# Half of a feed-forward down product by Strassen's seven products, with up and down of a chunk in turn

## The chip, the cores and the metric

The kernel runs on one core of a Trainium2 chip. The metric is the device time of one execution in microseconds (us), the median of several runs. The engines are TensorE (PE, matmul; PEld is its loading of weights), VectorE (DVE), ScalarE (ACT), GpSimd (POOL) and SyncE (SP), which issues the loads. Each runs its own program in order and waits on semaphores.

## The reference, cut to what matters

Two transformer-like blocks are applied to 256 tokens of 2048 features in float32. The part that is changed is the feed-forward of the first block:

```python
m = rms_norm(h, mlp_pre_gain)                 # 256 x 2048
z = square(relu(m @ w_up))                    # w_up 2048 x 8192
z = z @ w_down                                # w_down 8192 x 2048
h = h + rms_norm(z, mlp_post_gain)
```

All other products (the mixing block before it, and the pooling and attention layers behind it) stay as they are.

## The kernel before, in words

**Precision.** A float32 product is made out of three matmuls. Each operand is split into a high part (rounded to the type that TensorE reads, fp32r) and a low part (what the rounding left), and high x high, high x low and low x high are summed in PSUM.

**Units and slots.** All weights stream once, as units of 128 x 1024 values (512 KB). `loads` in the SP program (DMA issues, L434) fills four raw slots; a raw slot is free when VectorE has made the low part of the unit that lay there four units ago. `highs` on ScalarE (L890) rounds a raw unit to its high part; `lows` on VectorE (L1354) subtracts that from the raw unit. High and low parts lie in eight split slots, and ScalarE may round unit n + 8 only when TensorE has used unit n (`unit_used`). On both engines `freed(n)` is the step "unit n is used, so make unit n + 8"; `units_of(job)` does it for all units of a job. Everything else that the two engines do stands between these steps, in an order written out by hand.

**Jobs.** A narrow job computes 256 output features for 256 tokens (weights stationary, L559 and L562); a unit holds four of its 16 tiles. A wide job computes 512 output columns with the activations stationary (L645, L646, L647, the three matmuls of a tile and a token half, all with 512 columns); a unit holds two tiles. A job accumulates in a pair of the four PSUM banks `job_banks`; jobs take the two pairs in turn. `bank_free` makes TensorE wait, at the first matmul into a bank, until the job that had the bank before was read out (`job.before`, `job.freed`).

**Up and down.** The 8192 hidden features go in eight chunks of 1024 (`SUPERS`). In a chunk `up` has four narrow jobs of four units and `down` four wide jobs of four units (8 tiles deep). The order is up 0, up 1, down 0, up 2, down 1, ..., up 7, down 6, down 7. The hidden activations of two chunks lie in `act_b`, 8 tiles each.

**What is done with a job's result.** `take_up` follows an up job: ScalarE copies one half of the job's banks (`part`, L909), VectorE adds the other (`gather`, L1371), squares the positive part (L1644), ScalarE writes the high part into `act_b` (L917), VectorE the low part (L1378). `take_down` follows a down job: in chunk 0 ScalarE copies the banks, scaled by a per-token factor, into `wide_rows` (L1095); in the later chunks VectorE adds them there (`add_down`, L1656). Behind the last chunk come squares, gains (L1664), the norm and the transposes (L683) for the pooling layer. The last two down jobs run by token halves (`wide_by_half`), so that the first half's norm can begin early.

**GpSimd** makes powers of a mean (L1980) and seven products of a row with a gain (L1987), and is idle otherwise.

## Time and profile before

| | |
|---|---|
| median of 3 runs | 2027.05 us (2026.92 to 2027.28) |
| profiled execution | 2026.42 us, span 2024.6 us |
| TensorE busy | 2003.6 us, 99% of the span |
| VectorE busy | 1410.6 us, 70% |
| ScalarE busy | 1019.1 us, 50% |
| GpSimd busy | 18.8 us, 1% |
| granted TensorE clock, mean | 0.998 |

The span is the time between the first and the last instruction of the profiled execution; the rest of its time lies around it. An engine's busy time is the union of its instructions. A matmul's duration on the page is not what it adds to the time, since the next one starts before it ends. A busy share is a mean over stages; a stage is read from the timeline of the engines in it.

### The profile page before, as it was taken

The page shows a single profiled execution, that of the slowest core. Times are in us where ns is not written, and L with a number is a line of the kernel's source. Part 1 is how long each engine was busy: PE and PEld are TensorE (multiplying, and loading weights), DVE is VectorE, ACT ScalarE, POOL GpSimd, SP SyncE. Part 2 cuts the span into 40 slices and gives each one's busy share as a digit, 9 for nine tenths or more (in the row PEclk, how much of TensorE's full clock was granted, in tenths as well). Part 3 has the DMA queues.
Part 4 walks back from the last instruction along what each step waited for, and adds up shares of the span by engine and source line. Part 5 has one row for each costly group of instructions (what it writes and reads, how often), then busy time and mean ns, then how long its engine had stood idle before and what let it go on. Part 6 is the DMA issues. An engine that isn't in the chain of part 4 may idle for free.

```text
span 2024.6 us, 28165 instructions
## 1 busy us (share of the span) xinstructions
PE 2003.6 (99%) x11357; PEld 1755.5 (87%) x11357; DVE 1410.6 (70%) x1757; ACT 1019.1 (50%) x1389; POOL 18.8 (1%) x24
## 2 busy tenths in 40 slices
PE   8999999999999999999999999999999999999998
PEld 7999988888888888888888898888888888888887
DVE  6999967665556555565577866566577888888764
ACT  5767554654444444444455555455444545454543
POOL 0000002000000000000000000000000000000000
PEclk9999999999999999999999999999999999999999
DMA  8555564876656566665637565657566454545573
GB/s 268 187 186 170 183 224 136 267 226 187 198 185 199 188 188 197 184 197 187 195 94 236 182 216 184 198 178 237 181 196 184 152 163 156 167 157 177 172 264 105
DMA packets 305635, 382.17 MB, mean 189 GB/s; under 512 B 11673, under 2 KB 237241, under 8 KB 303968
## 3 DMA queue, kind: packets, MB, share of 16 engines
q1 hardware_dynamic: 305360, 380.30, 58.9%
q8 instruction: 90, 1.47, 0.3%
q14 instruction: 41, 0.34, 0.0%
q10 hardware_dynamic: 144, 0.07, 0.0%
HBM read 376.12 MB, written 4.19 MB: 188 GB/s over the span
## 4 chain that ended last, share of the span: by engine, by line
PE 98%; issue 1%; DVE 1%; DMA 0%; ACT 0%; POOL 0%; ACTq 0%; POOLq 0%; SPq 0%; DVEq 0%
PE job_banks L559 33%; PE job_banks L562 17%; PE job_banks L645 11%; PE job_banks L647 11%; PE job_banks L646 11%; PE job_banks L531 3%; PE job_banks L530 3%; PE job_banks L532 3%; PE aux_banks L825 2%; PE aux_banks L683 1%; PE aux_banks L531 0%; PE aux_banks L530 0%; PE aux_banks L532 0%; DMA scratch<-in_mix_pre_gain 0%; PE aux_banks L647 0%
## 5 line engine op out<-in xcount | busy, mean ns | idle before, releaser
L1354 DVE TENSOR_TENSOR weights_low<-raw_weights,weights_high 128x1024 fp32r<-128x1024 f32 x696 | 843.3, 1225 | 469.6 <-ACT weights_high L890 464.5
L890 ACT ACTIVATE weights_high<-raw_weights 128x1024 fp32r<-128x1024 f32 x696 | 728.5, 1057 | 596.8 <-PE job_banks L647 246.4
L559 PE MATMUL job_banks<-act_a,weights_high 128*128 128x512 f32 (+1 forms) x1992 | 590.5, 382 | 2.3 <-DVE act_a L1378 2.2
L562 PEld LDWEIGHTS job_banks<-act_a,weights_low 128*128 128x128 f32 x1880 | 348.4, 188 | 76.3
L562 PE MATMUL job_banks<-act_a,weights_low 128*128 128x256 f32 (+1 forms) x1880 | 368.8, 278 | 0.0
L559 PE MATMUL job_banks<-act_b,weights_high 128*128 128x512 f32 x1024 | 327.0, 401 | 0.0
L559 PEld LDWEIGHTS job_banks<-act_a,weights_high 128*128 128x128 f32 x1992 | 302.2, 190 | 3.8 <-issue 2.8
L645 PE MATMUL job_banks<-weights_high,act_b 128*128 128x512 f32 x736 | 287.3, 390 | 0.0
L647 PE MATMUL job_banks<-weights_high,act_b 128*128 128x512 f32 x736 | 286.4, 389 | 0.0
L646 PE MATMUL job_banks<-weights_low,act_b 128*128 128x512 f32 x736 | 286.4, 389 | 0.0
L562 PEld LDWEIGHTS job_banks<-act_b,weights_low 128*128 128x128 f32 x1024 | 192.3, 188 | 45.3
L562 PE MATMUL job_banks<-act_b,weights_low 128*128 128x256 f32 x1024 | 201.8, 278 | 0.0
L647 PEld LDWEIGHTS job_banks<-weights_high,act_b 128*128 128x128 f32 x736 | 138.1, 188 | 28.9
L530 PE MATMUL job_banks<-act_a,weights_high 128*128 128x256 f32 x576 | 163.2, 283 | 0.0
L531 PE MATMUL job_banks<-act_a,weights_high 128*128 128x256 f32 x576 | 163.0, 283 | 0.0
L532 PE MATMUL job_banks<-act_a,weights_low 128*128 128x256 f32 x576 | 163.0, 283 | 0.0
L646 PEld LDWEIGHTS job_banks<-weights_low,act_b 128*128 128x128 f32 x736 | 138.2, 188 | 28.3
L645 PEld LDWEIGHTS job_banks<-weights_high,act_b 128*128 128x128 f32 x736 | 138.1, 188 | 28.0
L559 PEld LDWEIGHTS job_banks<-act_b,weights_high 128*128 128x128 f32 x1024 | 157.3, 189 | 0.8
L531 PEld LDWEIGHTS job_banks<-act_a,weights_high 128*128 128x128 f32 x576 | 110.6, 192 | 0.0
L530 PEld LDWEIGHTS job_banks<-act_a,weights_high 128*128 128x128 f32 x576 | 110.6, 192 | 0.0
L532 PEld LDWEIGHTS job_banks<-act_a,weights_low 128*128 128x128 f32 x576 | 110.6, 192 | 0.0
(156 smaller groups left out, 1700.2 us busy)
## 6 DMA issues: line engine op xcount, KB each, us to landing
raw_weights<-in_w_up SPq DMA_DIRECT2D x128, 512.0 KB, 3.8
raw_weights<-in_w_down SPq DMA_DIRECT2D x128, 512.0 KB, 4.3
raw_weights<-in_w_in_b SPq DMA_DIRECT2D x128, 512.0 KB, 4.2
raw_weights<-in_w_in SPq DMA_DIRECT2D x80, 512.0 KB, 3.8
raw_weights<-in_w_in_a SPq DMA_DIRECT2D x64, 512.0 KB, 4.6
raw_weights<-in_w_out SPq DMA_DIRECT2D x32, 512.0 KB, 4.7
raw_weights<-in_w_out_a SPq DMA_DIRECT2D x32, 512.0 KB, 4.2
raw_weights<-in_w_v SPq DMA_DIRECT2D x32, 512.0 KB, 4.4
```

Of the source, the lines that this page charges most:

```text
L530: e.matmul(o[:, f, :], wh[:, k, cols], xh, start=kt == 0 and f == 0, stop=False)
L531: e.matmul(o[:, f, :], wh[:, k, cols], xl, start=False, stop=False)
L532: made = e.matmul(o[:, f, :], wl[:, k, cols], xh, start=False, stop=kt == job.tiles - 1 and f == 1)
L559: made = e.matmul(o_both, wh[:, k, f * P:(f + 1) * P], rhs, start=opens, stop=False)
L562: made = e.matmul(o[:, 0, low_toks], wl[:, k, f * P:(f + 1) * P], x[:, first + kt, 0, low_toks], start=False, stop=kt == job.tiles - 1)
L645: e.matmul(o, xh, wh[:, k, :], start=opens and kt == 0, stop=False)
L646: e.matmul(o, xh, wl[:, k, :], start=False, stop=False)
L647: made = e.matmul(o, xl, wh[:, k, :], start=False, stop=closes and kt == job.tiles - 1)
L683: made = e.transpose(aux[:, c, i * P:(i + 1) * P], n[:, k * P:(k + 1) * P], ident[:, :])
L825: made = e.matmul(scores_of(half)[:, g, :], q[:, g, half * P:(half + 1) * P], key_t[:, head, 0:(half + 1) * P], start=True, stop=True)
L890: e.activation(high[:, s, :], raw[:, r, :], ACT.Copy).then_inc(*high_done.inc(n))
L1354: e.tensor_tensor(low[:, s, :], raw[:, r, :], high[:, s, :].bitcast(F32), ALU.subtract).then_inc(*low_done.inc(n))
```

## The change

For the column blocks 0 to 511 and 512 to 1023 of down (half of it) a `Sevenfold` job replaces two wide jobs. It takes two neighbouring feature tiles, the two token halves and the two column blocks as a 2 x 2 by 2 x 2 product, and forms seven products where there were eight. Four of them accumulate in the banks of `aux` over all eight chunks; three accumulate in job banks within a chunk, in both banks of the job's pair and in the first bank of the other pair, and are added to three sums in `wide_rows` when the chunk's job ends. Behind the last chunk the four output blocks are put together.

The operands of the seven products need sums and differences. Those of the weights are made by VectorE from the two raw units of a pair of tiles (`mix_weights`), into one buffer `mixed`. Those of the hidden activations are made by GpSimd (`sums_over_tokens`), and then split into high and low parts by ScalarE and VectorE (`split_sums`). A pair of tiles gives four units in the order OWN, CORNER, OUTER, INNER (two, one, two and two products; CORNER has 512 columns); the last pair has INNER, OUTER, OWN, CORNER. Down of a chunk now follows up of the same chunk directly. The per-token factor is applied once, at the end, instead of at each add. The upper half of `act_b` holds the token sums; the buffer for descriptors of software DMA is made smaller.

```diff
+OWN, CORNER, OUTER, INNER = "own", "corner", "outer", "inner"
+PAIR_ORDER = (OWN, CORNER, OUTER, INNER)
+LAST_PAIR_ORDER = (INNER, OUTER, OWN, CORNER)
...
+class Sevenfold:
+    def __init__(self, weight, first_tile, tiles, c0):
+        self.tiles, self.wide, self.direct = tiles, True, False
+        self.raws, self.kinds = [], []
+        self.pairs = tiles // 2
+        for j in range(self.pairs):
+            k = first_tile + 2 * j
+            for c in (c0, c0 + WIDE):
+                rows = weight[k * P:(k + 2) * P, c:c + WIDE]
+                self.raws.append((rows.rearrange("(k p) n -> p k n", p=P), 2))
+            order = PAIR_ORDER if j < self.pairs - 1 else LAST_PAIR_ORDER
+            self.kinds += [(kind, 2 * j) for kind in order]
...
-        down = [wide_jobs(w_down, s * Z_TILES, Z_TILES) for s in range(SUPERS)]
+        seven = [Sevenfold(w_down, s * Z_TILES, Z_TILES, 0) for s in range(SUPERS)]
+        down = [wide_jobs(w_down, s * Z_TILES, Z_TILES)[2:] for s in range(SUPERS)]
...
-        order = mix_b + mix_a + begun + ended + proj + up[0]
-        for s in range(1, SUPERS):
-            order += up[s] + down[s - 1]
-        order += down[-1] + pool_u + [j for _, _, j in gates_and_groups] + proj_a
+        order = mix_b + mix_a + begun + ended + proj
+        for s in range(SUPERS):
+            order += up[s] + [seven[s]] + down[s]
+        order += pool_u + [j for _, _, j in gates_and_groups] + proj_a
...
+            if job in seven:
+                banks_of.append(2 * (1 - job.pair))
+                in_bank[4], in_bank[5] = (job, 3), (job, 4)
...
+        for s, job in enumerate(seven):
+            job.freed = [(taken if s else kept, (job.id, part)) for part in range(3)]
...
+        def parts_ended_by(job, n):
+            return {(INNER, 2 * job.pairs - 2): (2,), (OUTER, 2 * job.pairs - 2): (0, 1)}.get(job.kinds[n - job.at], ())
...
-                while issued <= min(upto, total - 1):
+                while issued < len(raws) and read_from[issued] <= upto:
...
-                    if n >= RAW_SLOTS:
-                        e.wait_ge(*low_done.at(n - RAW_SLOTS))
+                    if r >= RAW_SLOTS:
+                        e.wait_ge(*low_done.at(read_until[r - RAW_SLOTS]))
...
+            def sevenfold(job, s):
+                for u, (kind, r) in enumerate(job.kinds):
+                    n, k = job.at + u, r
+                    slot = n % SPLIT_SLOTS
+                    e.wait_ge(*low_done.at(n))
+                    terms = {OWN: ((0, k, 0, aux[:, 0, :], None), (1, k + 1, 0, aux[:, 1, :], None)),
+                             CORNER: ((0, Z_TILES + k + 1, 1, aux[:, 2, :], None),),
+                             OUTER: ((0, Z_TILES + k, 0, banks[:, 2 * job.pair, :], 0),
+                                     (1, Z_TILES + k + 1, 0, banks[:, 2 * job.pair + 1, :], 1)),
+                             INNER: ((0, Z_TILES + k, 1, banks[:, 2 * (1 - job.pair), :], 2),
+                                     (1, k + 1, 1, aux[:, 3, :], None))}[kind]
+                    for place, tile, half, o, part in terms:
+                        if part is not None and r == 0:
+                            bank_free(job, part)
...
+                        e.matmul(o, xh, high[:, slot, cols], start=opens, stop=False)
+                        e.matmul(o, xh, low[:, slot, cols], start=False, stop=False)
+                        made = e.matmul(o, xl, high[:, slot, cols], start=False, stop=closes)
+                    made.then_inc(*unit_used.inc(n))
...
+                    if kind in (OUTER, INNER):
+                        e.wait_ge(*weights_mixed.at((kind, r)))
...
+            def units_after_up(s, c, job):
+                for n in range(job.at, job.last + 1):
+                    freed(n)
+                    if n == job.at + 1:
+                        split_sums(s, c)
...
+            def take_seven(s):
+                job = seven[s]
+                for n in range(job.at, job.last + 1):
+                    freed(n)
+                    if n == job.at + 1:
+                        split_sums(s, len(up[s]) - 1)
+                    for part in parts_ended_by(job, n) if s == 0 else ():
+                        bank, dst = sums_of_seven(job)[part]
+                        e.wait_ge(*unit_used.at(n))
+                        e.activation(dst, banks[:, bank, :], ACT.Copy).then_inc(*kept.inc((job.id, part)))
...
+            def mix_weights(r):
...
+                e.wait_ge(*raw_ready[a].at(r))
+                e.wait_ge(*raw_ready[b].at(r + 1))
+                e.tensor_tensor(outer, raw[:, b, :].rearrange("p (a n) -> p a n", a=2), raw[:, a:b + 1, 0:WIDE],
+                                ALU.subtract).then_inc(*weights_mixed.inc((OUTER, r)))
+                e.wait_ge(*weights_mixed.at((OUTER, r)))
+                e.tensor_tensor(inner[:, 0, :], lower_right, outer[:, 0, :], ALU.subtract).then_inc(
+                    *weights_mixed.inc(("half", r)))
+                e.wait_ge(*weights_mixed.at(("half", r)))
+                e.tensor_tensor(inner[:, 1, :], inner[:, 0, :], lower_left, ALU.subtract).then_inc(
+                    *weights_mixed.inc((INNER, r)))
...
+                    if r + 1 in read_from and read_from[r] == read_from[r + 1] == n:
+                        e.wait_ge(*low_done.at(n - 1))
+                        mix_weights(r)
...
+            def combine_seven(job):
...
+            def take_seven(s):
+                job = seven[s]
+                for n in range(job.at, job.last + 1):
+                    freed(n)
+                    if n == job.at + 1:
+                        split_sums(s, len(up[s]) - 1)
+                    for part in parts_ended_by(job, n) if s else ():
+                        bank, dst = sums_of_seven(job)[part]
+                        e.wait_ge(*unit_used.at(n))
+                        signal_before, event = seven[s - 1].freed[part]
+                        e.wait_ge(*signal_before.at(event))
+                        e.tensor_tensor(dst, dst, banks[:, bank, :], ALU.add).then_inc(*taken.inc((job.id, part)))
+                if s == SUPERS - 1:
+                    combine_seven(job)
+                    for half, c in ((1, 1), (0, 1), (1, 0), (0, 0)):
+                        scale_down(s, c, half)
...
+            def sums_over_tokens(s, c, z):
...
+                e.tensor_tensor(s1, x21, x22, ALU.add).then_inc(*sums_made.inc(("first", s, c)))
+                e.tensor_tensor(s3, x11, x21, ALU.subtract).then_inc(*sums_made.inc(("third", s, c)))
+                e.wait_ge(*sums_made.at(("first", s, c)))
+                e.tensor_tensor(s2, s1, x11, ALU.subtract).then_inc(*sums_made.inc(("second", s, c)))
+                e.wait_ge(*sums_made.at(("second", s, c)))
+                e.tensor_tensor(s4, x12, s2, ALU.subtract).then_inc(*sums_made.inc((s, c)))
...
-    nc = bacc.Bacc("TRN2", target_bir_lowering=False, num_devices=1)
+    nc = bacc.Bacc("TRN2", target_bir_lowering=False, num_devices=1, dynamic_dma_scratch_size=1024)
```

The first `take_seven` is ScalarE's, the second VectorE's; `mix_weights` and the lines behind it are VectorE's, `sums_over_tokens` is GpSimd's.

## Rows read from the trace of the kernel before

**Rows 1.** The page: busy time by engine, and the chain that ended last.
```profile
PE 2003.6 (99%) x11357; PEld 1755.5 (87%) x11357; DVE 1410.6 (70%) x1757; ACT 1019.1 (50%) x1389; POOL 18.8 (1%) x24
...
PE 98%; issue 1%; DVE 1%; DMA 0%; ACT 0%; POOL 0%; ACTq 0%; POOLq 0%; SPq 0%; DVEq 0%
```

**Rows 2.** Waits, whole span: who waited for whom; us in total, times, longest.
```profile
DVE weights_low L1354 <- ACT weights_high L890: 464.5, 374, 5.2
```

**Rows 3.** Timeline of TensorE: start us, us, instruction; xN is N merged.
```profile
354.76 0.63 PE L559 MATMUL job_banks<-act_a,weights_high 128*128 128x512 f32 x2
...
570.70 0.63 PE L559 MATMUL job_banks<-act_a,weights_high 128*128 128x512 f32 x2
...
608.32 0.63 PE L559 MATMUL job_banks<-act_a,weights_high 128*128 128x512 f32 x2
...
609.02 0.40 PE L645 MATMUL job_banks<-weights_high,act_b 128*128 128x512 f32 x1
...
652.55 0.61 PE L559 MATMUL job_banks<-act_a,weights_high 128*128 128x512 f32 x2
```

**Rows 4.** Groups by line and form: busy us, mean ns | idle before, releaser.
```profile
L1354 DVE TENSOR_TENSOR weights_low<-raw_weights,weights_high 128x1024 fp32r<-128x1024 f32 x696 | 843.3, 1225 | 469.6 <-ACT weights_high L890 464.5
...
L1378 DVE TENSOR_TENSOR act_b<-value,act_b 128x512 fp32r<-128x512 f32 x32 | 22.2, 694 | 25.0 <-ACT act_b L917 25.0
...
L890 ACT ACTIVATE weights_high<-raw_weights 128x1024 fp32r<-128x1024 f32 x696 | 728.5, 1057 | 596.8 <-PE job_banks L647 246.4
```

**Rows 5.** Timeline of VectorE behind an up job, twice (the second cut).
```profile
588.08 1.23 DVE L1354 TENSOR_TENSOR weights_low<-raw_weights,weights_high 128x1024 fp32r<-128x1024 f32 x1 [1.56 <-ACT weights_high L890]
589.22 0.68 DVE L1371 TENSOR_TENSOR value<-job_banks,partial 128x512 f32<-128x512 f32 x1
589.94 0.69 DVE L1644 SCALAR_TENSOR_TENSOR value<-value 128x512 f32<-128x512 f32 x1
591.40 0.69 DVE L1378 TENSOR_TENSOR act_b<-value,act_b 128x512 fp32r<-128x512 f32 x1 [0.77 <-ACT act_b L917]
...
610.37 1.22 DVE L1354 TENSOR_TENSOR weights_low<-raw_weights,weights_high 128x1024 fp32r<-128x1024 f32 x1 [1.56 <-ACT weights_high L890]
```

**Rows 6.** Loads: count, KB each, median us from issue to landing.
```profile
raw_weights<-in_w_down SPq DMA_DIRECT2D x128, 512.0 KB, 4.3
```

**Rows 7.** GpSimd: a group, a line (ns min/median/max), timeline; VectorE beside it.
```profile
L1980 POOL TENSOR_TENSOR rstd<-sumsq,minus_half 128x1 f32<-128x1 f32 x12 | 6.6, 548 | 1996.8 <-DVE sumsq L1386 1996.8
...
L1987 POOL TENSOR_TENSOR wide_rows<-resid,scratch x7: 1281/1728/2262, 329.5 to 347.3; 128x512 f32<-128x512 f32 x7
...
329.55 7.29 POOL L1987 TENSOR_TENSOR wide_rows<-resid,scratch 128x512 f32<-128x512 f32 x4 [1.04 <-DVE resid L1613]
...
333.39 2.31 DVE L1354 TENSOR_TENSOR weights_low<-raw_weights,weights_high 128x1024 fp32r<-128x1024 f32 x1
```

**Rows 8.** TensorE behind its idle time; windows (us, busy by engine, PEclk, DMA, GB/s).
```profile
1055.51 1.84 PE L559 MATMUL job_banks<-act_a,weights_high 128*128 128x256 f32 x8 [2.21 <-DVE act_a L1378]
...
1056.00:1057.00 1.00, 1.00 (x7) 1.00 (x5) 0.94 (x2) 0.00 (x0) 0.33 (x1) 0.50 0.00 0
...
1058.00:1059.00 1.00, 1.00 (x7) 1.00 (x6) 1.00 (x2) 0.60 (x1) 0.00 (x0) 0.50 0.07 16
1059.00:1060.00 1.00, 1.00 (x10) 1.00 (x10) 1.00 (x3) 0.60 (x1) 0.00 (x0) 0.92 0.00 0
```

**Rows 9.** Timeline of ScalarE: copies of an up job's part, two of them.
```profile
395.39 0.58 ACT L909 ACTIVATE partial<-job_banks 128x512 f32<-128x512 f32 x1
...
610.24 0.58 ACT L909 ACTIVATE partial<-job_banks 128x512 f32<-128x512 f32 x1
```

**Rows 10.** Timeline of VectorE: the last add of a down job.
```profile
1049.60 0.75 DVE L1656 SCALAR_TENSOR_TENSOR wide_rows<-job_banks,inverse_mean_square,wide_rows 128x512 f32<-128x512 f32 x1
```

**Rows 11.** Windows: one down stage (us, busy of PE, PEld, DVE, ACT, POOL).
```profile
609.02:652.56 43.54, 43.54 (x195) 36.05 (x194) 25.41 (x25) 17.97 (x18) 0.00 (x0) 1.00 0.64 198
```

More of the change, by code:

```diff
@@ L136, in __init__ @@
             self.units.append((rows.rearrange("(k p) n -> p k n", p=P), self.per_unit))
+        self.raws = self.units
+        self.kinds = [(OWN, u) for u in range(len(self.units))]
         self.count = len(self.units)
         self.direct = False
+        self.id = self.at = self.last = self.pair = self.bank = self.before = self.freed = None
+class Sevenfold:
[10 more added lines that the diff above has]
+            self.kinds += [(kind, 2 * j) for kind in order]
+        self.count = len(self.kinds)
         self.id = self.at = self.last = self.pair = self.bank = self.before = self.freed = None
@@ L307, in build @@
             banks_of = [2 * job.pair, 2 * job.pair + 1]
+            if job in seven:
+                banks_of.append(2 * (1 - job.pair))
+                in_bank[4], in_bank[5] = (job, 3), (job, 4)
             if job.direct:
@@ L1124, in scalar @@
-            after = down[s][2].at + SPLIT_SLOTS
+                    square_down(c, half)
+            def units_after_up(s, c, job):
[14 more added lines that the diff above has]
+                if s == SUPERS - 1:
+                    e.wait_ge(*unit_used.at(job.last))
+                    e.wait_ge(*x_low.at(("z_sums", s, len(up[s]) - 1)))
+                    e.activation(value[:, 0, :], aux[:, 1, :], ACT.Copy).then_inc(*kept.inc("second product"))
+                    e.wait_ge(*inv_square_made.at(1))
+                    for half, c in ((1, 1), (0, 1), (1, 0), (0, 0)):
+                        e.wait_ge(*combined.at((half, c)))
+                        square_down(c, half)
@@ new lines, in scalar @@
+            highs(after + 6)
+            for s in range(SUPERS):
+                for c, job in enumerate(up[s]):
+                    if s == 0 and c == 0:
+                        take_up(s, c, proj[-1].last)
+                        units_of(job)
+                        continue
+                    if c:
+                        units_after_up(s, c - 1, job)
+                    else:
+                        units_of(job)
+                    take_up(s, c, down[s - 1][-1].last if s else proj[-1].last)
+                    if s == 0 and c in (1, 2):
+                        sums_of_squares("up", c - 1)
+                take_seven(s)
+                if s < SUPERS - 1:
+                    for c in (2, 3):
+                        units_of(down[s][c - 2])
+                        take_down(s, c, 0)
+                        take_down(s, c, 1)
@@ L1125, in scalar @@
+            s = SUPERS - 1
+            after = down[s][0].at + SPLIT_SLOTS
             take_down(s, 2, 0)
@@ new lines, in units_after_up, with factors_of_up @@
+            def units_after_up(s, c, job):
+                for n in range(job.at, job.last + 1):
+                    freed(n)
+                    if n == job.at + 1:
+                        split_sums(s, c)
+            def factors_of_up(half):
+                mean_squares("up", half, ("up", half, 3))
+                e.wait_ge(*mean_square.at(("up", half)))
+                e.reciprocal(inv_square[:, half:half + 1], sumsq[:, half, 7:8]).then_inc(
+                    *inv_square_made.inc(("plain", half)))
+                e.wait_ge(*inv_square_made.at(("plain", half)))
+                e.tensor_scalar(inv_root[:, half:half + 1], inv_square[:, half:half + 1], ROOT, None,
+                                ALU.mult).then_inc(*inv_square_made.inc(half))
@@ new lines, in vector @@
+            lows(after + 6)
+            for s in range(SUPERS):
+                for c, job in enumerate(up[s]):
+                    if s == 0 and c == 0:
+                        take_up(s, c)
+                        units_of(job)
+                        continue
+                    if c:
+                        units_after_up(s, c - 1, job)
+                    else:
+                        units_of(job)
+                    take_up(s, c)
+                    if s == 0 and c in (2, 3):
+                        factors_of_up(c - 2)
+                take_seven(s)
+                if s < SUPERS - 1:
+                    for c in (2, 3):
+                        units_of(down[s][c - 2])
+                        take_down(s, c, 0)
+                        take_down(s, c, 1)
@@ L1697, in vector @@
+            s = SUPERS - 1
+            after = down[s][0].at + SPLIT_SLOTS
             take_down(s, 2, 0)
@@ L1988, in gpsimd @@
                                         ALU.mult).then_inc(*row_gained.inc(("up", half, c)))
+                if (name, half) == (("up", "post"), 1):
+                    for s in range(SUPERS):
+                        for c, job in enumerate(up[s]):
+                            sums_over_tokens(s, c, value_of(job))
         for program in (sync, tensor, scalar, vector, gpsimd):
```

198 lines of the change are left out of this document (118 added, 80 removed).

## Prediction

> **What bounds the kernel now.** I read the page first: TensorE is busy 2003.6 of 2024.6 us and is 98% of the chain that ended last [rows 1]. So what counts is how many matmuls there are and whether their operands are late. The wait list says who paces whom: VectorE's longest wait, 464.5 us, is for ScalarE's rounding of the weights [rows 2], and that rounding needs a split slot that TensorE has given back. In most stages, then, VectorE has time over. TensorE's timeline gives the rate: a down stage runs from 609.02 to 652.55, 192 matmuls in 43.53 us or 0.2267 us each; the tiles of an up job start 0.697 apart (54 steps from 570.70 to 608.32), so a job of 16 tiles takes 11.15 us and four take 44.6 [rows 3]. The duration of one matmul on the page is longer than that spacing because matmuls overlap; the spacing is the price. The profiled execution took 2026.42 us, 0.03% under the median of 2027.05; the sum below is made against it.
>
> **What is removed.** For a pair of feature tiles and two column blocks, before issues 24 matmuls and after 21. With four pairs in each of eight chunks that is 96 matmuls, 96 x 0.2267 = 21.8 us, or 2.72 us a chunk. Half of a chunk's down takes 96 x 0.2267 = 21.76 us before and 84 x 0.2267 = 19.04 us after, if nothing is late.
>
> **What is added.** VectorE gets three subtractions of weights per pair (1024, 512 and 512 columns), low parts for 12 full and 4 half units a chunk where there were 8 full ones, and one split of token sums per up job; its adds out of PSUM go from 8 to 7. The nearest rows: 1.23 us for 1024 columns, 0.69 for 512 [rows 4]; back to back they start 1.14 and 0.72 apart [rows 5]. A mix is 1.23 + 0.69 + 0.69 and two dependences, 2.65 us. Over a whole chunk VectorE has some 74 us of work (36 full and 4 half low parts, 4 mixes, 4 takes of an up job, 4 splits, 7 adds) for 85 us of TensorE, which would fit. But a third of it falls into 19 us, and the eight split slots hold only two pairs, 9.5 us. So I follow VectorE's queue, which runs in program order.
>
> **The queue, t = 0 where the seven products start.** Units 0 to 15 are the sevenfold job's, those from 16 the plain down jobs'. Unit n + 8 can be rounded only when unit n is used. At t = 0 the low part of unit 7 is next. It starts at 1.35 (609.02 to 610.37), the gather of the last up job 1.14 later, its product 0.72 after that and the low part of z 1.46 later again [rows 3, 5]; VectorE is free at 5.4. Then: mix of pair 2 to 8.0; low parts 8 and 9 to 9.8; split of the sums to 10.4; low parts 10 and 11 to 12.7; mix of pair 3 to 15.4. The last pair opens with the INNER operand, the mix's last result, so ScalarE rounds it only then, 1.06 us [rows 4], and low part 12 ends at 17.8. TensorE wanted it at 14.3. Low parts 13 to 17 end at 23.0. Unit 18's raw slot is the one that unit 14's low part gave back at 20.1; a load lands 4.3 us after its issue [rows 6] and is rounded in 1.06, so low part 18 ends at 26.7, 19 at 27.9, 20 at 29.0. Only behind low part 20 does VectorE's program add the third product to its sum (0.69): 29.7. The first plain down job writes the bank of that product and waits for that add. It starts at 29.7, where TensorE, even after its wait for unit 12, was ready near 22.6. The next stage starts **7.9 us later a chunk than before** (29.7 - 21.76), not 2.7 earlier. The floor, with no gap for the load or for ScalarE, is 1.35 + 24.6 us of VectorE's own instructions = 26.0, still 4.2 us later a chunk. Behind that add nothing is late: in the plain down jobs VectorE has 1.5 us over per unit of 2.72 us and catches up.
>
> **GpSimd.** It forms the token sums, four 128x128 operations per up job, while VectorE works. No row shows this shape. A 128x512 one took 1.28 to 2.26 us and a 128x1 power 0.55 [rows 7]; so one takes between 0.32 (a quarter of 1.28) and 0.97 (a quarter of the way from 0.55 to 2.26), and I take 0.65 between them, 2.6 us per up job. While GpSimd ran four of them from 329.55, a VectorE low part took 2.31 us instead of 1.23 [rows 4, 7]: half speed. Less the 0.77 us in which VectorE waits anyway, an up job costs VectorE 1.0 us (0 to 1.6). In the up jobs with a mix VectorE then has 11.2 us of work in 11.15, so 0.1 is carried over; in the sevenfold stretch 1.0 lies on the path. The Trainium skill, GPSIMD Engine Reference, section Architecture, gives a floor of about 2.5 cycles an element for two inputs; by it, an estimate, a 128x128 operation would take 0.27 us, VectorE would lose some 0.2 us per up job and the sum would be 6 us less, but no row here shows that shape.
>
> **The clock.** TensorE's idle time of 2.21 us up to 1055.51 was followed by a granted clock of 0.50 (1.2 GHz) until about 1059, some 3.3 us, and then full speed again [rows 8]. After the change TensorE is idle some 7 us in each chunk; the same 3.3 us at half speed cost 1.65 us (0 if the clock stays up; 3.3 if it falls a second time on the path). I take 1.65.
>
> **First and last chunk.** In chunk 0 ScalarE copies the products, behind its rounding of unit 20 but not behind VectorE's low part 20: 28.1 instead of 29.7. But the kernel enters late there: the last up job of chunk 0 ends at 354.76 + 3 x 11.15 = 388.2, and its part is copied at 395.39, 7.2 us later, against 1.2 usually (609.02 to 610.24) [rows 3, 9]. Today the split slots cover those 6 us; after the change the gather frees the bank of the third product 3.4 us into the sevenfold job. Another 9 us of mixes, sums and contention fall into the same up jobs, of which idle time may hide half, so I put 10 us (6 to 15). At the end the recombination is 7 operations on 128x512 and four scalings, 11 x 0.7 = 8 us, in front of the adds of the last two jobs; I let the stage that followed the last add at 1049.60 [rows 10] start 4 us later (0 to 8).
>
> **At no cost.** The loads are the same eight of 512 KB a chunk. The constants that SP issues behind chunk 1's up loads go out some 65 us later, long before the pooling stage reads them. The z split's wait for the previous down is over before the up job ends. ScalarE gets 9 us more a chunk; in a down stage it is busy 18.0 of 43.5 us [rows 11]. Without these covers each would cost its own length.
>
> **Sum.** Chunks 1 to 7: 29.7 + 1.1 + 1.65 = 32.4, less 21.76, is 10.6 each, 74.5. Chunk 0: 28.1 + 1.0 + 1.65 + 10 - 21.76 = 19. End: 4. Together +97.5, so 2026.4 + 97.5 = 2124.
>
> **Rivals.** (1) VectorE keeps up, the bound stays TensorE and the 21.8 us come: 2005. It decides at one point: VectorE must finish the third product's add by 19.04, that is do 24.6 us of instructions in 17.7. For it: VectorE is idle 18 of 43.5 us in a down stage [rows 11]. Against it: program order and the slot rule keep it from working ahead. 5%. (2) VectorE bounds the stretch, but neither GpSimd nor the clock costs and loads may come early: 4.2 to 7.9 us a chunk with 6 to 15 for the ends, 2062 to 2097: 25%. (3) The delays feed each other: contention at its upper end and carried from up job to up job, the clock low twice a chunk, 14 us a chunk and 25 for the ends, 2150 to 2175: 14%. (4) It does less than it says; the matmul count speaks against it, and only a chance balance gives no change: 2%. The forecast, 2097 to 2150, has the other 54%.
>
> The range 2075 to 2155 holds the forecast and most of (2), some 8 in 10. About 0.2% is what a measurement of this kernel can tell from no change. Faster 0.05, same 0.02, slower 0.93.
>
> **What would show it.** In the trace after: gaps of TensorE at the last pair of each sevenfold job (about 3 us) and in front of the first plain down job (about 7), the latter released by VectorE's add of the third product; VectorE busy almost without a gap in those 30 us; low parts near 2 us while GpSimd adds; a granted clock below 1 behind each gap; a chunk period near 98 us against 88.1 (44.6 + 43.5). A period of 85.4 without gaps would show the queue argument wrong; a gap at another place, that the order of VectorE's work is misread.

## The result, and the profile after

The changed kernel takes **2121.56 us** (median of 5 runs, 2119.96 to 2122.44) beside 2026.92 us before (5 runs on the same chip): a ratio of 1.0467, 95% interval 1.0455 to 1.0479. The profiled execution has a span of 2119.5 us, 94.9 more than before, and a mean granted clock of 0.979. The forecast was slower, 2124 us, range 2075 to 2155.

The page of the changed kernel, busy time by engine and the chain that ended last:

```profile
PE 2021.8 (95%) x11261; PEld 1755.9 (83%) x11261; DVE 1568.7 (74%) x1951; ACT 1085.1 (51%) x1485; POOL 114.7 (5%) x152
...
PE 83%; DVE 8%; DMA 3%; issue 2%; ACT 2%; SPq 0%; POOL 0%; ACTq 0%; POOLq 0%; DVEq 0%
```

Against [rows 1] TensorE has 96 instructions fewer, as counted, and yet 18 us more busy time: it ran at a lower clock. Its share of the chain fell from 98% to 83%; of these 15 points 7 went to VectorE, 3 to DMA, 2 to ScalarE and 1 to issue (the rest is rounding). The work left TensorE and the end of the kernel followed other engines. The waits of TensorE in the same trace (us in total, times, longest) name the places:

```profile
PE job_banks L709 <- DVE wide_rows L1855: 39.2, 7, 7.1
PE job_banks L733 <- DVE weights_low L1503: 24.6, 8, 3.2
PE job_banks L709 <- ACT wide_rows L1221: 7.0, 1, 7.0
PE job_banks L733 <- DVE value L1520: 4.3, 1, 4.3
```

L709 is the first matmul of a plain down job, L733 one of the seven products, L1855 VectorE's add of a product to its sum, L1221 ScalarE's copy of it in chunk 0. None of these waits was there before. In the timeline of TensorE (the idle time before an instruction and its releaser in brackets) they look like this:

```profile
388.27 0.40 PE L733 MATMUL aux_banks<-weights_high,act_b 128*128 128x512 f32 x1
...
396.16 0.72 PE L733 MATMUL job_banks<-weights_high,act_b 128*128 128x512 f32 x1 [4.30 <-DVE value L1520]
...
423.47 0.80 PE L709 MATMUL job_banks<-weights_high,act_b 128*128 128x512 f32 x1 [7.02 <-ACT wide_rows L1221]
...
689.45 0.40 PE L733 MATMUL aux_banks<-weights_high,act_b 128*128 128x512 f32 x1
...
707.59 0.80 PE L733 MATMUL job_banks<-weights_high,act_b 128*128 128x512 f32 x1 [3.16 <-DVE weights_low L1503]
...
720.93 0.79 PE L709 MATMUL job_banks<-weights_high,act_b 128*128 128x512 f32 x1 [5.45 <-DVE wide_rows L1855]
...
1119.48 0.52 PE L709 MATMUL job_banks<-weights_high,act_b 128*128 128x512 f32 x1 [4.50 <-DVE wide_rows L1855]
```

The seven products of chunk 3 start at 689.45; the last pair opens 18.14 us later, after a gap of 3.16, and the plain job 31.48 us later, after one of 5.45. From the plain job of chunk 0 (423.47) to that of chunk 7 (1119.48) there are seven chunks of 99.43 us, where before a chunk took 88.1 (prediction, from [rows 3]): 11.3 us more each. In these chunks the plain job starts 30.4 to 31.7 us behind the seven products and 31.2 in the mean. What VectorE did in those 31 us:

```profile
694.13 0.74 DVE L1527 TENSOR_TENSOR act_b<-value,act_b 128x512 fp32r<-128x512 f32 x1 [0.77 <-ACT act_b L1012]
694.79 1.48 DVE L1484 TENSOR_TENSOR mixed_weights<-raw_weights 128x1024 f32<-128x1024 f32 x1
696.31 0.83 DVE L1487 TENSOR_TENSOR mixed_weights<-raw_weights,mixed_weights 128x512 f32<-128x512 f32 x1
...
704.49 0.69 DVE L1490 TENSOR_TENSOR mixed_weights<-mixed_weights,raw_weights 128x512 f32<-128x512 f32 x1
706.31 2.36 DVE L1503 TENSOR_TENSOR weights_low<-mixed_weights,weights_high 128x1024 fp32r<-128x1024 f32 x2 [1.12 <-ACT weights_high L985]
708.59 4.09 DVE L1503 TENSOR_TENSOR weights_low<-raw_weights,weights_high 128x1024 fp32r<-128x1024 f32 x4
715.01 2.53 DVE L1503 TENSOR_TENSOR weights_low<-raw_weights,weights_high 128x1024 fp32r<-128x1024 f32 x2 [2.34 <-ACT weights_high L985]
719.05 1.23 DVE L1503 TENSOR_TENSOR weights_low<-raw_weights,weights_high 128x1024 fp32r<-128x1024 f32 x1 [1.51 <-ACT weights_high L985]
720.20 0.68 DVE L1855 TENSOR_TENSOR wide_rows<-wide_rows,job_banks 128x512 f32<-128x512 f32 x1
...
1145.38 0.68 DVE L1810 TENSOR_TENSOR wide_rows<-wide_rows,job_banks 128x512 f32<-128x512 f32 x1
```

Low parts 12 and 13 start at 706.31, 14 to 17 at 708.59, 18 and 19 at 715.01, 20 at 719.05, and only behind them stands the add, at 720.20; TensorE starts 0.05 us after its end. The last line is the last add of a down job, 25.9 us after the plain job's start at 1119.48. ScalarE's timeline shows why low part 12 and units 18 to 20 come late:

```profile
705.22 2.00 ACT L985 ACTIVATE weights_high<-mixed_weights 128x1024 fp32r<-128x1024 f32 x2 [6.06 <-DVE mixed_weights L1490]
...
713.92 1.06 ACT L985 ACTIVATE weights_high<-raw_weights 128x1024 fp32r<-128x1024 f32 x1 [3.33 <-DMA raw_weights<-in_w_down]
...
717.97 1.06 ACT L985 ACTIVATE weights_high<-raw_weights 128x1024 fp32r<-128x1024 f32 x1 [1.68 <-DMA raw_weights<-in_w_down]
```

It stood idle for 6.06 us until VectorE's mix was there, and later for loads, whose raw slots VectorE gives back. The clock beside it, in windows (us; busy of PE, PEld, DVE, ACT and POOL; granted clock; DMA share; GB/s):

```profile
707.60:710.00 2.40, 2.40 (x6) 1.92 (x7) 2.40 (x3) 2.40 (x4) 0.00 (x0) 0.50 0.00 0
710.00:714.00 4.00, 4.00 (x12) 3.12 (x11) 2.67 (x3) 0.67 (x2) 0.00 (x0) 0.54 0.73 210
...
720.90:722.00 1.10, 1.07 (x3) 0.88 (x4) 1.10 (x2) 0.74 (x1) 0.00 (x0) 0.50 0.71 221
722.00:723.00 1.00, 1.00 (x4) 0.81 (x3) 1.00 (x3) 0.60 (x1) 0.00 (x0) 0.50 0.83 264
723.00:724.00 1.00, 1.00 (x4) 0.77 (x3) 1.00 (x2) 0.46 (x1) 0.00 (x0) 0.55 0.69 212
```

The clock is at half (1.2 GHz) behind both gaps, for some 6 us behind the first and nearly 3 behind the second. What that costs shows in the two plain jobs of a chunk: 21.76 us before, 23.3 to 24.8 in chunks 0 to 6 here (720.93 to 744.20 in chunk 3), 23.66 in the mean. Last, the timeline of GpSimd, the four token sums of one up job, and below them the fourth sum of an up job of chunk 0, where VectorE was idle beside it:

```profile
693.44 0.46 POOL L2181 TENSOR_TENSOR token_sums<-value 128x128 f32<-128x128 f32 x1 [7.99 <-DVE value L1798]
693.86 0.47 POOL L2182 TENSOR_TENSOR token_sums<-value 128x128 f32<-128x128 f32 x1
694.27 0.92 POOL L2184 TENSOR_TENSOR token_sums<-token_sums,value 128x128 f32<-128x128 f32 x1
695.27 1.32 POOL L2186 TENSOR_TENSOR token_sums<-value,token_sums 128x128 f32<-128x128 f32 x1
```

```profile
376.44 0.46 POOL L2186 TENSOR_TENSOR token_sums<-value,token_sums 128x128 f32<-128x128 f32 x1
```

### The profile page after: what moved, and what is told of

It reads as the page before. It is cut to its first block, busy times and chain, and to the rows that moved or that the text cites. A ratio compares the mean times of both kernels' runs of the same rounds, so it can differ in the third digit from the quotient of the medians.

```text
span 2119.5 us, 28539 instructions
## 1 busy us (share of the span) xinstructions
PE 2021.8 (95%) x11261; PEld 1755.9 (83%) x11261; DVE 1568.7 (74%) x1951; ACT 1085.1 (51%) x1485; POOL 114.7 (5%) x152
## 4 chain that ended last, share of the span: by engine, by line
PE 83%; DVE 8%; DMA 3%; issue 2%; ACT 2%; SPq 0%; POOL 0%; ACTq 0%; POOLq 0%; DVEq 0%
PE job_banks L623 30%; PE job_banks L626 15%; PE job_banks L709 8%; PE job_banks L710 8%; PE job_banks L711 8%; DVE weights_low L1503 4%; PE job_banks L595 3%; PE job_banks L596 3%; PE job_banks L594 3%; DMA raw_weights<-in_w_down 3%; PE aux_banks L914 1%; ACT weights_high L985 1%; DVE mixed_weights L1484 1%; DVE mixed_weights L1487 1%; DVE mixed_weights L1490 1%
## 5 line engine op out<-in xcount | busy, mean ns | idle before, releaser
L1503 DVE TENSOR_TENSOR weights_low<-raw_weights,weights_high 128x1024 fp32r<-128x1024 f32 (+1 forms) x696 | 822.0, 1201 | 389.9 <-ACT weights_high L985 385.9
L985 ACT ACTIVATE weights_high<-raw_weights 128x1024 fp32r<-128x1024 f32 (+1 forms) x696 | 711.0, 1036 | 523.6 <-PE job_banks L626 178.5
L709 PE MATMUL job_banks<-weights_high,act_b 128*128 128x512 f32 x480 | 194.7, 406 | 46.2 <-DVE wide_rows L1855 39.2
L626 PEld LDWEIGHTS job_banks<-act_b,weights_low 128*128 128x128 f32 x1024 | 192.3, 188 | 45.2
L710 PE MATMUL job_banks<-weights_low,act_b 128*128 128x512 f32 x480 | 192.4, 401 | 0.0
L711 PE MATMUL job_banks<-weights_high,act_b 128*128 128x512 f32 x480 | 191.8, 400 | 0.0
L709 PEld LDWEIGHTS job_banks<-weights_high,act_b 128*128 128x128 f32 x480 | 93.6, 195 | 69.1 <-DVE wide_rows L1855 42.2
L711 PEld LDWEIGHTS job_banks<-weights_high,act_b 128*128 128x128 f32 x480 | 93.5, 195 | 20.4
L710 PEld LDWEIGHTS job_banks<-weights_low,act_b 128*128 128x128 f32 x480 | 93.7, 195 | 19.3
```

The source lines that it names most:

```text
L626: made = e.matmul(o[:, 0, low_toks], wl[:, k, f * P:(f + 1) * P], x[:, first + kt, 0, low_toks], start=False, stop=kt == job.tiles - 1)
L709: e.matmul(o, xh, wh[:, k, :], start=opens and kt == 0, stop=False)
L710: e.matmul(o, xh, wl[:, k, :], start=False, stop=False)
L711: made = e.matmul(o, xl, wh[:, k, :], start=False, stop=closes and kt == job.tiles - 1)
L985: e.activation(high[:, s, 0:width], source_of(n), ACT.Copy).then_inc(*high_done.inc(n))
L1503: e.tensor_tensor(low[:, s, 0:width], source_of(n), high[:, s, 0:width].bitcast(F32), ALU.subtract).then_inc(*low_done.inc(n))
```

## The experiments

Each ratio is against the kernel before on the same chip (2026.2 to 2026.9 us in all of them, so that times of different runs can be set side by side to about 1 us). Edits are to the changed kernel unless another is named, and the diffs show their main lines.

**1. The add brought forward in VectorE's program.** The third product's add follows low part 17 (the step for unit 9) instead of low part 20; it still waits for the unit that ends the product.

```diff
-return {(INNER, 2 * job.pairs - 2): (2,), (OUTER, 2 * job.pairs - 2): (0, 1)}.get(job.kinds[n - job.at], ())
+return {9: ((2, job.at + 12),), 13: ((0, job.at + 13), (1, job.at + 13))}.get(n - job.at, ())
...
-                        e.wait_ge(*unit_used.at(n))
+                        e.wait_ge(*unit_used.at(unit))
```

> The same work; only the place of one add is moved: VectorE (in chunk 0 ScalarE's copy) takes the third product out of its bank right after the low part of unit 17, not after that of unit 20. Theory (the add stands too late in VectorE's program): TensorE's gap in front of the first plain down job goes, that job starts where the seven products end, 25.9 us after their start instead of 31.5. 5.5 x 8 = 44 us, and some 10 more if the clock then stays up: 2065 to 2080 us. Rival (late loads and low parts hold TensorE up anyway, the bank wait only comes last): the gap moves to the operands of units 16 to 18 and at most 10 us are gained, 2110 or more.

Measured: 2068.26 us, ratio 1.0205 (1.019 to 1.022), clock 0.990. TensorE's waits in this run:

```profile
PE job_banks L733 <- DVE weights_low L1503: 24.2, 8, 3.2
...
PE job_banks L709 <- DVE wide_rows L1855: 1.8, 3, 0.7
```

The wait in front of the plain job went from 39.2 + 7.0 to 1.8 us and the kernel became 53 us faster, with the same instructions on every engine. The stall at the last pair did not change. So more than half of the loss was the place of one 0.7 us add in an in-order program: 44 us of waiting, and the low clock behind it, some 13 us (the two plain jobs took 21.8 us in the mean instead of 23.66, seven times). Some 5 us of that came back at the end, where a wait that was there already (L771 for VectorE) grew from 10.5 to 16.0.

**2. The gap filled.** Behind the seven products of chunks 0 to 6 TensorE does 22 matmuls of other data into the one idle bank; everything else stays, VectorE's late add too.

```diff
+spare = banks[:, 2 * (1 - seven[s].pair) + 1, :]
+for _ in range(22 if s < SUPERS - 1 else 0):
+    e.matmul(spare, act_a[:, 0, 0, 0:P], act_a[:, 0, :, :].rearrange("p a n -> p (a n)"),
+             start=True, stop=True)
```

> 22 idle matmuls of 512 columns (5.0 us) into a bank that nobody uses are put behind the seven products of chunks 0 to 6, in TensorE's gap of 4.5 to 7 us. The result is not touched. Theory (the low clock behind the gap costs 1.3 us a chunk on the path): granted clock 1.0 where down begins, 7 x 1.3 = 9 us less, 2108 to 2115; where the gap was shorter than 5.0 us a few tenths are given back. Rival (behind the gap VectorE, not TensorE, sets the pace, or the clock falls anyway): 2119 or more.

Measured: 2110.30 us, ratio 1.0419 (1.0398 to 1.0439), clock 0.989. A window of this run behind the gap, columns as above:

```profile
718.20:720.00 1.80, 1.80 (x8) 1.49 (x9) 1.80 (x3) 1.54 (x2) 0.00 (x0) 1.00 0.69 221
```

Where the changed kernel has 0.50 behind the gap, here the clock stays at 1.00. Useless work made the kernel 11.3 us faster (uncertain by some 4, by the interval). The trace places it: in chunks 1 to 6 the two plain jobs take 21.92 us in the mean instead of 23.68, 1.8 us less each; that is what the clock behind this gap cost. In chunk 0 the filling did not help. The clock fell all the same, and the plain jobs took 23.5 us as before:

```profile
424.00:426.00 2.00, 2.00 (x6) 1.54 (x6) 1.31 (x2) 2.00 (x4) 0.00 (x0) 0.50 0.64 188
```

**3. GpSimd's sums made small.** GpSimd computes one column of each token sum; the other columns are zero, so VectorE's and ScalarE's work is the same and the values are not.

```diff
-s1, s2, s3, s4 = (token_sums[:, i, :] for i in range(4))
+s1, s2, s3, s4 = (token_sums[:, i, 0:1] for i in range(4))
+x11, x21, x12, x22 = (x[:, 0:1] for x in (x11, x21, x12, x22))
...
```

> GpSimd forms only one column of each token sum (the rest of the sums is zero), so the four operations nearly vanish beside VectorE; splits and matmuls stay. Theory as predicted (1.0 us on the path and 0.1 carried, per chunk): 9 us less, 2110 to 2114. Rival (what the trace of the changed kernel shows, 0.45 us in the mix that runs beside GpSimd): 3 to 5 us less, 2116 to 2119. Second rival (nothing on the path): 2121.

Measured: 2116.60 us, ratio 1.0448 (1.0433 to 1.0464). VectorE's mix behind an up job in this run, to set beside 1.48 and 0.83 above:

```profile
693.14 1.22 DVE L1484 TENSOR_TENSOR mixed_weights<-raw_weights 128x1024 f32<-128x1024 f32 x1
694.39 0.69 DVE L1487 TENSOR_TENSOR mixed_weights<-raw_weights,mixed_weights 128x512 f32<-128x512 f32 x1
```

GpSimd's company costs these two 0.26 and 0.14 us, with the split that follows the product (0.74 for 0.69) 0.45 us per up job, and 5 us over the whole kernel. That is little beside the interval of the ratio, which touches that of the change, but the trace agrees: from plain job to plain job a chunk takes 98.97 us (421.83 to 1114.60 in seven chunks) instead of 99.43, 0.46 less, and chunk 0 is 1.6 us shorter. The rival of this run was right, my term of 1.1 us a chunk too large.

**4. The last pair in the order of the others**, so that its mix has more time.

```diff
-LAST_PAIR_ORDER = (INNER, OUTER, OWN, CORNER)
+LAST_PAIR_ORDER = PAIR_ORDER
```

> The last pair takes its units in the order of the other pairs (OWN, CORNER, OUTER, INNER). The adds move with them. Theory (both ScalarE's rounding behind the mix, 1.1 us, and the raw slots that units 14 and 15 gave back late, 2 to 3 us, lie on the path to the add): the add ends 3.3 us earlier, 27 us less, 2090 to 2100. Rival (only the rounding is on the path, loads are hidden): 1.1 x 8 = 9 us less, 2112. Second rival (INNER last makes the bank later still): slower than 2121.

A miss: 2148.25 us, ratio 1.0601 (1.0585 to 1.0617), clock 0.972, slower than the change itself. The first plain job starts at 735.74, 34.5 us after the seven products (701.26). VectorE's timeline in front of it:

```profile
730.26 2.49 DVE L1503 TENSOR_TENSOR weights_low<-raw_weights,weights_high 128x1024 fp32r<-128x1024 f32 x2 [1.86 <-ACT weights_high L985]
732.67 1.28 DVE L1855 TENSOR_TENSOR wide_rows<-wide_rows,job_banks 128x512 f32<-128x512 f32 x2
733.87 1.22 DVE L1503 TENSOR_TENSOR weights_low<-raw_weights,weights_high 128x1024 fp32r<-128x1024 f32 x1
735.00 0.68 DVE L1855 TENSOR_TENSOR wide_rows<-wide_rows,job_banks 128x512 f32<-128x512 f32 x1
```

The stall at the last pair did shrink, from 3.2 to 2.0 us at most. But INNER is now the last of the sixteen units, and the add that TensorE waits for follows INNER: it moved behind low part 23 and behind the two adds that nobody is waiting for. My theory had followed the operands and not the add; the second rival, that INNER last makes the bank later still, came true. The miss says the same as run 1, from the other side.

**5. Both at once**: the last pair in the order OWN, INNER, OUTER, CORNER, with the add behind low part 16.

```diff
-LAST_PAIR_ORDER = (INNER, OUTER, OWN, CORNER)
+LAST_PAIR_ORDER = (OWN, INNER, OUTER, CORNER)
...
-return {(INNER, 2 * job.pairs - 2): (2,), (OUTER, 2 * job.pairs - 2): (0, 1)}.get(job.kinds[n - job.at], ())
+return {8: ((2, job.at + 13),), 14: ((0, job.at + 14), (1, job.at + 14))}.get(n - job.at, ())
...
```

> Two edits: the last pair in the order OWN, INNER, OUTER, CORNER, so that its first unit needs no mixed operand, and the third product's add right after the low part of unit 16. Theory (with the add early, what is left is the wait for the last pair, 3.1 us a chunk, of which 1.1 is ScalarE's rounding behind the mix): the wait falls to about 2 us, 8 x 1.2 = 10 us under the run with the early add alone (2068): 2055 to 2060, and to 2045 if the clock then falls less. Rival (loads hold units 16 to 20): 2068 or more.

Measured: 2044.74 us, ratio 1.0090 (1.0075 to 1.0106), clock 0.994. The wait for low parts fell to 14.0 us (8 times, 2.0 at most). What is left I put down to VectorE's amount of work in this stretch. That no other order inside the stretch would remove it was not tested; the next run takes work out of the stretch.

**6. A plain down job in front of the seven products**, in chunks 0 to 6, on top of run 5: up, plain job, seven products, plain job. VectorE then meets the mixes of the seven products in a stretch where it has time over.

```diff
-            order += up[s] + [seven[s]] + down[s]
+            order += up[s] + ([down[s][0], seven[s], down[s][1]] if s < SUPERS - 1 else [seven[s]] + down[s])
...
```

> The same products and operands; in chunks 0 to 6 one of the two plain down jobs runs before the seven products, so that the takes of the last up job and the mix of pair 1 lie beside a job that leaves VectorE time; the last pair in the order OWN, INNER, OUTER, CORNER, the add right after the low part of unit 16. Theory (only VectorE's load within the sevenfold stretch and the order of its program took the gain): TensorE does not wait in these chunks, 7 x 2.72 = 19 us under before; chunk 7 and the end cost some 5: 2010 to 2018. Rival (VectorE is too slow for the seven products wherever they stand): a wait of 2 us or more stays in front of the last pair, 2030 or more.

Measured: 2025.07 us (11 runs), ratio 0.9992 (0.9983 to 1.0001). TensorE's waits of this run that belong to the feed-forward:

```profile
PE job_banks L709 <- DVE act_b L1536: 3.7, 1, 3.7
PE job_banks L709 <- DVE wide_rows L1864: 3.3, 1, 3.3
PE aux_banks L733 <- DVE weights_low L1512: 3.2, 2, 2.0
```

In chunk 3 the seven products start at 746.17, and the add starts 17.80 us later:

```profile
746.17 0.39 PE L733 MATMUL aux_banks<-weights_high,act_b 128*128 128x512 f32 x1
```

```profile
763.97 0.68 DVE L1864 TENSOR_TENSOR wide_rows<-wide_rows,job_banks 128x512 f32<-128x512 f32 x1
```

The plain job behind them starts at 765.21, 19.04 us after them: the whole saving. The stalls are gone from chunks 1 to 6, as expected; the time is 7 us over the expectation. Two places are left in which the old order remains or something is late: chunk 0 and chunk 7.

**7. Up and down of a chunk in turn, alone.** The kernel before with this order and no seven products.

```diff
-        order = mix_b + mix_a + begun + ended + proj + up[0]
-        for s in range(1, SUPERS):
-            order += up[s] + down[s - 1]
-        order += down[-1] + pool_u + [j for _, _, j in gates_and_groups] + proj_a
+        order = mix_b + mix_a + begun + ended + proj
+        for s in range(SUPERS):
+            order += up[s] + down[s]
+        order += pool_u + [j for _, _, j in gates_and_groups] + proj_a
...
```

> The kernel before with one part of the change alone: down of a chunk follows up of the same chunk, all products plain. Theory (the order costs nothing where VectorE has 1.5 us over in each unit): 2025 to 2029, no gap of TensorE behind the up jobs. Rival (the order itself is part of the loss: the last up job's results come too late for down of the same chunk): 2 us a chunk or more, 2040 or more.

Measured: 2031.40 us (10 runs), ratio 1.0023 (1.0014 to 1.0032), some 2 us above the expected range. One gap is new, and a window of the same run shows the clock behind it:

```profile
399.84 0.47 PE L645 MATMUL job_banks<-weights_high,act_b 128*128 128x512 f32 x1 [3.17 <-DVE act_b L1378]
```

```profile
400.00:404.00 4.00, 4.00 (x12) 3.10 (x12) 3.56 (x3) 2.11 (x2) 0.00 (x0) 0.59 0.64 215
```

3.17 us of gap and 0.41 x 4 = 1.6 of clock make 4.8, all of the 5 us. The order costs something in chunk 0 and nothing in the chunks behind it, whose up jobs start 88.1 us apart as before (436.92, 525.03, 613.13 and so on).

**8. Plain job first, but the add late and the last pair as in the changed kernel** (run 6 with the two edits of run 5 undone).

> As the changed kernel, last pair and place of the add as there; only that in chunks 0 to 6 one plain down job runs before the seven products. Theory (VectorE saves the takes of the last up job in the stretch, 3.5 us, and nothing else): the add ends near 26.8 us instead of 31.4, 7 x 4.6 = 32 us less, 2085 to 2095. Rival (the place of the stretch is all that matters): near before, 2030 or less.

Measured: 2100.72 us, ratio 1.0368 (1.0354 to 1.0382), 5.7 above the expected range; the rival is refuted. The place of the stretch is worth 21 us by itself: the wait at the last pair fell from 24.6 to 6.8 us. One line of its waits says why it is not worth more:

```profile
PE job_banks L709 <- DVE wide_rows L1864: 51.4, 7, 8.6
```

With VectorE relieved the add still stands behind low part 20, and TensorE waits 51.4 us for it. Time over on VectorE doesn't help an instruction that its program puts late.

**9. The last chunk plain**, on top of run 6: seven chunks with the seven products, recombined behind chunk 6.

```diff
+SEVENS = SUPERS - 1
...
-            order += up[s] + ([down[s][0], seven[s], down[s][1]] if s < SUPERS - 1 else [seven[s]] + down[s])
+            order += up[s] + ([down[s][0], seven[s], down[s][1]] if s < SEVENS else down[s])
...
```

> As the run with the plain job in front of the seven products (2025.1 us), but the last chunk has two plain down jobs, so that seven chunks save twelve matmul units' worth each and nothing of the seven products stands near the end. My theory: each of chunks 0 to 6 gives its whole saving, 12 x 0.2267 = 2.72 us, as chunks 1 to 6 showed no stall there; that is 2026.4 - 7 x 2.72 = 2007.4, and with the gap of 3.65 us in chunk 0 kept, about 2011: expected 2008 to 2015. Rival: the saving was never whole, because the seven products run slower than their units or the clock is lower in the chunks with them (the mean was 0.995), and the time stays at 2020 to 2027.

Measured: 2014.45 us (5 runs), ratio 0.9938 (0.9925 to 0.9952): 10.6 us less than run 6, although a chunk's saving of 2.7 was given up. The traces of both runs show where. From the start of down in chunk 7 to the first matmul of the pooling layer run 6 took 55.0 us (991.44 to 1046.47), run 9 45.2 (993.25 to 1038.48), 9.8 less. In that stretch of run 6 TensorE stood idle for 6.5 us: 1.97 at the last pair, 3.25 in front of the plain jobs for the add of the third product, 1.27 at the transposes. And the clock was low behind two of these gaps (windows of run 6):

```profile
1008.40:1013.00 4.60, 4.60 (x13) 3.63 (x14) 4.01 (x4) 4.30 (x5) 0.00 (x0) 0.63 0.43 140
1023.70:1031.00 7.30, 7.24 (x19) 5.72 (x20) 7.27 (x12) 2.93 (x8) 0.00 (x0) 0.58 0.62 199
```

0.37 x 4.6 and 0.42 x 7.3 make 4.8. Together 11.3, less the 2.7 saved, are 8.6 of the 9.8. Run 9 has neither an idle TensorE nor a low clock there.

**10. The rows of the gains later.** On top of run 9, SyncE takes the two gain rows (1 MB each) behind the up loads of chunk 1 and not in front of them.

```diff
             through(up[0][1])
+            through(up[1][-1])
             e.wait_ge(*taken.at((proj[-1].id, 1)))
...
-            through(up[1][-1])
```

> As the last kernel, and the sync engine's queue takes the two rows of the gains (1 MB each) behind the up loads of chunk 1 and not in front of them. If the gap of 3.65 us in chunk 0 comes from loads that these rows delay, it shrinks to below 1 us and the time is 2 to 4 us under the last kernel's: 2004 to 2012. Rival: the gap is VectorE's own (it waits for act_b of the first up job of chunk 0, made in order behind other work), and then it stays above 3 us and the time within 1 us of the last kernel's.

Measured: **2010.07 us** (4 runs, 2008.90 to 2010.98), ratio 0.9917 (0.9904 to 0.9931), clock 0.998. The wait in chunk 0 in run 9 and in run 10:

```profile
PE job_banks L710 <- DVE act_b L1536: 4.3, 1, 4.3
```

```profile
PE job_banks L710 <- DVE act_b L1536: 1.1, 1, 1.1
```

The gain is a little over the expected 2 to 4 us, and the wait did not quite fall below 1. So the lateness in chunk 0 came mostly from loads behind those rows; the 4.4 us are the 3.2 of the gap and some of the clock behind it, which was 0.72 from 400 to 410 us in run 9 and 1.00 here. This version is 0.8% faster than the kernel before and 5.3% faster than the change.

## Why the prediction was right

**The cause.** Forecast: VectorE's in-order program puts the third product's add behind low part 20, and the next plain job waits for it. Runs 1, 4 and 8 show it: the place of the add alone moved the time by 53 us down, 27 up (with the operands earlier), and kept it at 2101 with VectorE relieved. The Trainium skill, PSUM — Partial Sum Buffer, section Engine vs sequencer instructions, says that ScalarE's, VectorE's and GpSimd's queues are strictly first in, first out; these traces agree (add at 720.20, directly behind the low part of 719.05).

**The queue.** Low part 12 was put at 17.8 us behind the start and TensorE took it up at 18.14. Low part 18 was put at 26.7 and ended at 26.8 (715.01 and half of 2.53). Low part 20 was put at 29.0 and ended at 30.8 (720.28 less 689.45): the load of unit 20 landed late, ScalarE waited 1.68 us for it, and I had let 19 and 20 follow 18 without a gap. The plain job started at 31.48 here and at 31.2 in the mean of the seven chunks, put at 30.8 with GpSimd's share.

**GpSimd: the term that was mis-sized.** I read half speed of VectorE from a 128x512 operation of GpSimd [rows 7] and put 1.0 + 0.1 us. Measured: 0.45 us per up job, 5 us in all. Low parts near 2 us, as I had foretold, were not to be seen; 1.48 for 1.22 was. Half speed was the wrong reading. The rows fit two engines that take turns by whole instructions: GpSimd's third sum ends 0.32 us behind VectorE's low part of z (695.19 against 694.87), its fourth 0.32 behind VectorE's first mix (696.59 against 696.27), though one lasted 0.74 us and the other 1.48, and the mix ends 1.08 behind the third sum. All sums of chunks 1 to 7 that fall beside these operations show the same offsets to 0.02 us. The fourth sum takes 0.46 us where VectorE leaves it alone (376.44) and 1.32 beside the mix. So what GpSimd costs VectorE is a wait for the rest of a sum that has begun, not half of VectorE's speed; no run tests this reading by itself. That the total of the queue still came out within 0.7 us in chunk 3 is partly luck: +0.65 in this term and -1.8 in the load of unit 20 cancel in part. The Trainium skill, GPSIMD Engine Reference, section Specifications, says that GpSimd shares its SBUF interfaces with VectorE and collides with instructions that have two SBUF inputs; run 3 agrees in kind, and gives the size.

**The clock.** Put at 1.65 us a chunk. The two plain jobs took 1.9 us more than before in the mean (23.66 against 21.76; 1.5 to 3.0), and run 2 took 1.8 of it away in six chunks. The clock also fell behind the first gap, for 6 us, but in the changed kernel TensorE is ahead of VectorE's add there in any case: that stretch is not on the path.

**First and last chunk.** Chunk 0 was put at +19. Its plain job started 35.2 us (423.47 less 388.27) behind the seven products, 13.4 more than 21.76; with the clock behind it chunk 0 cost 15.2. The term of 10 us for lateness was 6 to 7 (35.2 less 28.1 and GpSimd's share), near its lower bound. Run 7 shows that about 5 of the 15 come with the order up, down and without the seven products. The end was put at +4, for the recombination: the last add comes 25.9 us behind the start of its stage, before 22.9 (1026.73 to 1049.60), so +3.0. But 1.7 of that is the clock at 0.57 behind the gap:

```profile
1119.48:1123.48 4.00, 4.00 (x11) 3.14 (x12) 3.56 (x5) 2.30 (x3) 0.00 (x0) 0.57 0.86 297
```

That leaves 1.3 for the recombination.

**The sum.** Each chunk counted with the clock behind its gap, as in the prediction: chunk 0 15.2 (put at 19), chunks 1 to 7 79.3 (74.5), the end 1.3 (4). Together 95.8, the delay of the last add (1145.38 less 1049.60); behind it 0.9 came back, so that the spans differ by 94.9 (97.5 forecast). The mechanism was right, but the 2.6 us between forecast and result are partly luck: 4.8 too little in one term and 3.8 and 2.7 too much in two others.

**The rivals.** (1), TensorE keeps the bound and 21.8 us come, needed the add within 19.04 us of the start. In run 6 it stands at 17.8 us in chunk 3 (763.97 less 746.17), and there the stall is gone: the condition was the right one, and another order meets it. Run 10 has 16.8 us of a possible 7 x 2.72 = 19.0. (2), 2062 to 2097, did not come: the clock on the path (seven times 1.9 and 1.7 at the end) and GpSimd (5) cost some 20 us. Even without them the time would have been near 2102, by these numbers, above its range, since the load of unit 20 came late and not early. (3) did not come: the delays don't add up from up job to up job. What the seven products cost in chunk 7 of run 6 is two gaps and the clock behind them (run 9); why run 10 stays 2.2 us short of 19.0 was not taken apart.

## What to carry to other kernels

A saving on the bounding engine is worth nothing if the read-out that frees its next bank stands late in another engine's in-order program: look up which instruction releases the first matmul of the next stage, and what stands in front of it in that program. Work for a second engine has to be placed where that engine has time over (here behind a plain job), not only fit in on average. When a stall can't be removed, keeping TensorE busy through it can pay: 22 useless matmuls bought 1.8 us in six of seven chunks.

## What was not expected of the hardware

The length of a gap did not tell whether the clock fell: behind 3.17 us of idle time it was 0.59 over the next 4 us (run 7, at 399.84), behind 1.97 it was 0.63 over the next 4.6 (run 6, at 1008.38), but behind 3.65 us in run 6, in the place where run 7 has its gap, it was 1.00 throughout:

```profile
400.00:410.00 10.00, 9.88 (x44) 8.18 (x45) 9.76 (x14) 6.44 (x10) 0.76 (x2) 1.00 0.32 105
```

In the changed kernel the low stretch lasted from nearly 3 us (from 720.9) to some 6 (from 707.6). And GpSimd and VectorE do not run side by side on these operations at a common lower speed: the one that started second ended a fixed time behind the other's end. For GpSimd's 128x128 sums that was 0.32 us, behind operations of 0.74 and 1.48 us alike; for VectorE's subtractions it was 1.08 us (128x1024) and 0.55 (128x512, 697.14 less 696.59), so far as the rows of this case go.
